# All of W_conv_out in fp32r parts, and the small parts ahead of the weights' parts

**Profiler page.** One profiled execution on the slowest core, in us unless ns is written; L12 is line 12 of the kernel. 1 busy time (PEld: TensorE's weight loads), 2 busy tenths in 40 slices (PEclk: granted clock), 3 DMA queues, 4 the chain that ended last, 5 costly groups with the idle time before them and its releaser, 6 DMA issues.

```text
span 422.6 us, 5702 instructions; the slowest of 8 cores (421.9 to 422.6 us)
## 1 busy us (share of the span) xinstructions
PE 415.0 (98%) x2029; PEld 343.8 (81%) x2029; DVE 310.8 (74%) x439; ACT 269.8 (64%) x387; POOL 8.3 (2%) x9
## 2 busy tenths in 40 slices
PE   8999999999999999999999999999999999999996
PEld 5778888888888888888898988987587888888885
DVE  2859655555555545544888899899899999999991
ACT  3757544544544444536977765678578998888770
POOL 0000000000000000000000101101000000000000
PEclk9999999999999999999999999999999999999999
DMA  8999999966668676475999999999999999999910
GB/s 205 317 325 332 336 311 333 308 206 186 178 178 224 192 199 197 146 216 156 304 293 319 323 292 313 251 343 327 343 318 331 333 330 298 329 335 328 311 45 25
DMA packets 30988, 112.34 MB, mean 266 GB/s; under 512 B 3568, under 2 KB 3568, under 8 KB 30960
## 3 DMA queue, kind: packets, MB, share of 16 engines
q1 hardware_dynamic: 30528, 110.90, 83.9%
q10 hardware_dynamic: 432, 1.08, 1.2%
HBM read 111.44 MB, written 0.52 MB: 265 GB/s over the span
## 4 chain that ended last, share of the span: by engine, by line
PE 87%; DMA 5%; DVE 4%; ACT 2%; issue 1%; SPq 1%; ACTq 0%; DVEq 0%
PE bank L373 25%; PE bank L377 25%; PE bank L374 25%; PE bank L396 7%; DMA x<-x_rows 5%; PE bank L410 4%; DVE w_lo L985 2%; PE bank L542 1%; ACT w_hi L682 1%; SPq L343 1%; PE bank L518 1%; PE bank L519 0%; ACT k_hi L846 0%; SPq L322 0%; DVE prob L1212 0%
## 5 line engine op out<-in xcount | busy, mean ns | idle before, releaser
L985 DVE TENSOR_TENSOR w_lo<-raw,w_hi 128x1024 fp32r<-128x1024 f32 x156 | 190.2, 1239 | 38.3 <-ACT w_hi L682 36.6
L682 ACT ACTIVATE w_hi<-raw 128x1024 fp32r<-128x1024 f32 x152 | 159.7, 1061 | 85.8 <-PE bank L377 82.2
L373 PE MATMUL bank<-w_hi,h 128*128 128x512 f32 (+1 forms) x344 | 135.5, 396 | 1.5 <-DVE h L993 1.0
L374 PE MATMUL bank<-w_hi,h 128*128 128x512 f32 (+1 forms) x344 | 132.2, 386 | 0.0
L377 PE MATMUL bank<-w_lo,h 128*128 128x512 f32 (+1 forms) x344 | 96.9, 386 | 0.0
L373 PEld LDWEIGHTS bank<-w_hi,h 128*128 128x128 f32 x344 | 64.9, 189 | 15.2 <-DVE h L993 2.1
L377 PEld LDWEIGHTS bank<-w_lo,h 128*128 128x128 f32 x344 | 63.3, 188 | 14.4 <-DVE w_lo L985 1.5
L374 PEld LDWEIGHTS bank<-w_hi,h 128*128 128x128 f32 x344 | 65.0, 189 | 11.7
L374 PE MATMUL bank<-w_hi,g_lo 128*128 128x512 f32 x172 | 67.0, 389 | 0.0
L373 PE MATMUL bank<-w_hi,g_hi 128*128 128x512 f32 x164 | 64.8, 395 | 0.0
L377 PE MATMUL bank<-w_lo,g_hi 128*128 128x512 f32 x164 | 47.0, 389 | 0.0
(11 more groups left out here) (127 smaller groups left out, 271.2 us busy)
## 6 DMA issues: line engine op xcount, KB each, us to landing
raw<-w_slabs SPq DMA_DIRECT2D x168, 512.0 KB, 10.7
g_land<-w_slabs SPq DMA_DIRECT2D x24, 512.0 KB, 13.2
h_land<-w_slabs SPq DMA_DIRECT2D x10, 512.0 KB, 10.9
raw<-w_pieces SPq DMA_DIRECT2D x3, 768.0 KB, 10.8
x<-x_rows SPq DMA_DIRECT2D x2, 512.0 KB, 19.1
x<-biases ACTq DMA_DIRECT2D x2, 512.0 KB, 9.2
raw<-first SPq DMA_DIRECT2D x2, 384.0 KB, 4.9
out<-x SPq DMA_DIRECT2D x2, 256.0 KB, 2.1
```

What stands on the lines that cost most here:

```text
L373: pe.matmul(dst, hi, w_hi[:, slot, cols], start=first, stop=False)
L374: pe.matmul(dst, lo, w_hi[:, slot, cols], start=False, stop=False)
L682: nc.scalar.activation(w_hi[:, ring(p), :], raw_piece(p), ACT.Copy).then_inc(hi_made, 1)
L985: nc.vector.tensor_tensor(lo, raw_piece(p), hi, ALU.subtract).then_inc(lo_made, 1)
```

**Timings so far.**

| | before |
|---|---|
| median of 3 runs | 423.78 us (423.55 to 424.79) |
| profiled execution: its own time | 424.35 us |
| its span, slowest core | 422.6 us (all cores 421.9 to 422.6) |
| granted clock of the cores | 0.998 to 1.0 |
| TensorE busy (PE) | 415.0 us, 98% |
| TensorE weight load (PEld) | 343.8 us, 81% |
| VectorE busy (DVE) | 310.8 us, 74% |
| ScalarE busy (ACT) | 269.8 us, 64% |
| GpSimd busy (POOL) | 8.3 us, 2% |
| read from HBM | 111.44 MB, 265 GB/s over the span |

**Task.**

```python
def causal_depthwise_conv(z, w):
    S = z.shape[1]
    zp = jnp.pad(z, ((0, 0), (CONV_K - 1, 0), (0, 0)))
    y = zp[:, 0:S] * w[0]
    for k in range(1, CONV_K):
        y = y + zp[:, k:k + S] * w[k]
    return y
...
def reference(x, ffn1_norm, ffn1_w_gate, ffn1_w_up, ffn1_w_down, mix_norm, w_in, conv_w,
              q_norm, k_norm, sinks, w_conv_out, w_attn_out, w_branch_gate, b_branch_gate,
              w_out, ffn2_norm, ffn2_w_gate, ffn2_w_up, ffn2_w_down):
    B, S = x.shape[0], x.shape[1]
    for l in range(DEPTH):
        x = x + FFN_RESIDUAL * swiglu(rms_norm(x, ffn1_norm[l]), ffn1_w_gate[l], ffn1_w_up[l], ffn1_w_down[l])

        h = rms_norm(x, mix_norm[l])
        p = h @ w_in[l]
        c0 = 3 * CONV_WIDTH
        gb, gc, vc = jnp.split(p[..., :c0], 3, axis=-1)
        q = p[..., c0:c0 + ATTN_WIDTH].reshape(B, S, N_Q_HEADS, HEAD_DIM)
        k = p[..., c0 + ATTN_WIDTH:c0 + ATTN_WIDTH + KV_WIDTH].reshape(B, S, N_KV_HEADS, HEAD_DIM)
        v = p[..., c0 + ATTN_WIDTH + KV_WIDTH:].reshape(B, S, N_KV_HEADS, HEAD_DIM)

        y_conv = (gb * causal_depthwise_conv(gc * vc, conv_w[l])) @ w_conv_out[l]

        q = rms_norm(q, q_norm[l])
        k = rms_norm(k, k_norm[l])
        y_attn = sliding_window_attention(q, k, v, sinks[l]) @ w_attn_out[l]

        g = jax.nn.sigmoid(h @ w_branch_gate[l] + b_branch_gate[l]).reshape(B, S, N_BRANCHES, D_MODEL)
        merged = g[:, :, 0] * y_conv + g[:, :, 1] * y_attn
        x = x + merged @ w_out[l]

        x = x + FFN_RESIDUAL * swiglu(rms_norm(x, ffn2_norm[l]), ffn2_w_gate[l], ffn2_w_up[l], ffn2_w_down[l])
    return x
```

**Patch.**

`whole` no longer names the four pieces of W_conv_out, so they get both parts like the rest. The second half of the convolution's result (`y32`) is split too, by ScalarE and VectorE, into `g_hi`. In the lists of ScalarE and VectorE the parts of keys, probabilities and merging are put ahead of the weights' parts of the same piece, the keys are turned one piece earlier, VectorE's `merge(0)` stands ahead of the weights' part, and the four sigmoids come 2 to 4 pieces later. Which places in SBUF a piece lands in is recomputed from when each place becomes free.

```diff
--- before.py
+++ after.py
@@ -88,7 +88,7 @@
 
     if CONVP <= p < YC:
         return PLAN[p - CONVP][0] in ("C", "v")
-    return YC + PPC <= p < YA
+    return False
 
 
 SPLIT = [p for p in range(PIECES) if not whole(p)]
@@ -110,7 +110,7 @@
 B_MULT_AT = {AT["v", 4 * c + 3] + 3: c for c in range(2)}
 GATE_AT = {AT["gate", PPC * c + PPC - 1] + 1: c for c in range(4)}
 
-TURN_KEYS_AT = CONVP + 6
+TURN_KEYS_AT = CONVP + 5
 S0, STEP = CONVP + 9, 8
 SCORE_AT = {S0 + STEP * g: g for g in range(GROUPS)}
 TURN_AT = {S0 + STEP * g + 7: g for g in range(GROUPS)}
@@ -149,7 +149,7 @@
 
 PLACES = landing_places()
 G_LAST = max(p for p, (place, _) in PLACES.items() if place[0] == "g")
-SIGMOID_AT = {YC - 1: 0, YC: 1, YC + 1: 2, YC + 2: 3}
+SIGMOID_AT = {YC + 1: 0, YC + 3: 1, YC + 4: 2, YC + 6: 3}
 
 
 def block_program(nc, x_rows, first, pieces0, pieces, table, vectors, biases, out):
@@ -308,6 +308,11 @@
 
             return (g_hi, g_lo, start) if start < PART else (g2_hi, g2_lo, start - PART)
 
+        def y_halves(c):
+
+            q, at = (g_lo, N) if c == 0 else (g_hi, 0)
+            return q[:, at:at + N], q[:, N - at:2 * N - at]
+
         def group(g):
 
             return g % 2, 4 * (g // 2), g % 2
@@ -594,6 +599,11 @@
                     channels(p, kind, i)
 
 
+            def y_parts(k, b):
+                hi, lo = y_halves(k // 4)
+                at = k % 4 * P
+                return hi[:, at:at + P], lo[:, at:at + P]
+
             for i in range(2 * PPC):
                 between(YC + i)
                 kk, c, j = i // PPC, i // 2 % 2, i % 2
@@ -604,17 +614,9 @@
 
                     pe.wait_ge(y_ready, 2)
                 k0 = 4 * kk + 2 * j
-                if kk == 0:
-
-                    if i == 0:
-                        pe.wait_ge(y_split, 1)
-                    panel_piece(YC + i, k0, [((3, 6)[c], 1)], KT,
-                                lambda k, b: (g_lo[:, N + k * P:N + (k + 1) * P], g_lo[:, k * P:(k + 1) * P]))
-                    continue
-                raw_w = raw_piece(YC + i)
-                whole_products(YC + i, [(bank[:, (3, 6)[c], :], y32[:, k * P:(k + 1) * P],
-                                         raw_w[:, (k - k0) * N:(k - k0 + 1) * N], k == 0, k == KT - 1)
-                                        for k in (k0, k0 + 1)])
+                if c == 0 and j == 0:
+                    pe.wait_ge(y_split, kk + 1)
+                panel_piece(YC + i, k0, [((3, 6)[c], 1)], KT, y_parts)
 
             def turn_merged(c):
                 pe.wait_ge(merged, c + 1)
@@ -858,9 +860,12 @@
                     act.wait_ge(b_turned, c)
                 nc.scalar.activation(b_cols, bank[:, B_BANKS[c], :], ACT.Copy).then_inc(b_read, 1)
 
-            def conv_hi():
-                act.wait_ge(y_ready, 1)
-                nc.scalar.activation(g_lo[:, N:2 * N], y32[:, 0:N], ACT.Copy).then_inc(y_hi, 1)
+            def conv_hi(c):
+                act.wait_ge(y_ready, c + 1)
+                if c:
+
+                    act.wait_ge(y_split, 1)
+                nc.scalar.activation(y_halves(c)[0], y32[:, c * N:(c + 1) * N], ACT.Copy).then_inc(y_hi, 1)
 
             def exps(g):
                 kv, t0, buf = group(g)
@@ -891,8 +896,6 @@
                     o_hi_part(WEIGH_AT[p])
                 if p - 2 in SCORE_AT:
                     exps(SCORE_AT[p - 2])
-                if p in TURN_AT:
-                    probs_hi_part(TURN_AT[p])
 
             def sigmoid(c):
                 act.wait_ge(gate_read, c + 1)
@@ -909,16 +912,21 @@
                     kv_read()
                 if p in B_READ_AT:
                     b_rows(B_READ_AT[p])
+
+                if p == TURN_KEYS_AT:
+                    k_hi_part()
+                if p in TURN_AT:
+                    probs_hi_part(TURN_AT[p])
+                if p == YA + PPC + 2:
+                    merged_hi(0)
                 split_hi(p + AHEAD)
                 if p == CONVP:
                     square_root(2, 20)
                     q_hi_part(1)
-                if p == TURN_KEYS_AT:
-                    k_hi_part()
                 if p - 1 in CONV_AT:
                     tap0(CONV_AT[p - 1])
-                if p - 2 in B_MULT_AT and B_MULT_AT[p - 2] == 0:
-                    conv_hi()
+                if p - 2 in B_MULT_AT:
+                    conv_hi(B_MULT_AT[p - 2])
                 attention(p)
                 if p - 1 in GATE_AT and GATE_AT[p - 1] == 1:
 
@@ -926,8 +934,6 @@
                     load_bias(1, 6)
                 if p in SIGMOID_AT:
                     sigmoid(SIGMOID_AT[p])
-                if p == YA + PPC + 2:
-                    merged_hi(0)
 
             def h2_hi(k):
                 act.wait_ge(x_turned, 3 + k // 4)
@@ -1191,9 +1197,10 @@
                 y = y32[:, c * N:(c + 1) * N]
                 nc.vector.tensor_tensor(y, bank[:, 6, :], y, ALU.mult).then_inc(y_ready, 1)
 
-            def conv_lo():
-                dve.wait_ge(y_hi, 1)
-                nc.vector.tensor_tensor(g_lo[:, 0:N], y32[:, 0:N], g_lo[:, N:2 * N].bitcast(F32), ALU.subtract)\
+            def conv_lo(c):
+                dve.wait_ge(y_hi, c + 1)
+                hi, lo = y_halves(c)
+                nc.vector.tensor_tensor(lo, y32[:, c * N:(c + 1) * N], hi.bitcast(F32), ALU.subtract)\
                   .then_inc(y_split, 1)
 
             def maximum(g):
@@ -1249,8 +1256,6 @@
                     maximum(SCORE_AT[p - 1])
                 if p - 3 in SCORE_AT:
                     inverse(SCORE_AT[p - 3])
-                if p - 1 in TURN_AT:
-                    probs_lo_part(TURN_AT[p - 1])
                 if p - 1 in WEIGH_AT:
                     o_lo_part(WEIGH_AT[p - 1])
 
@@ -1289,28 +1294,30 @@
                     kv_sums()
                 if p in GATE_AT:
                     gate(GATE_AT[p])
+                if p == YA + PPC:
+                    merge(0)
+                if p == YA + PPC + 3:
+                    merged_lo(0)
+                if p == TURN_KEYS_AT + 1:
+                    k_lo_part()
+                if p - 1 in TURN_AT:
+                    probs_lo_part(TURN_AT[p - 1])
                 weights(p)
                 if p == CONVP:
                     v_lo_part()
                     norm_keys()
                     q_lo_part(1)
-                if p == TURN_KEYS_AT + 1:
-                    k_lo_part()
                 if p - 1 in CONV_AT:
                     conv_u(CONV_AT[p - 1])
                 if p - 2 in CONV_AT:
                     conv_taps(CONV_AT[p - 2])
                 if p in B_MULT_AT:
                     times_b(B_MULT_AT[p])
-                if p - 4 in B_MULT_AT and B_MULT_AT[p - 4] == 0:
-                    conv_lo()
+                if p - 4 in B_MULT_AT:
+                    conv_lo(B_MULT_AT[p - 4])
                 attention(p)
                 if p in (YA - 2, YA):
                     conv_branch((p - YA + 2) // 2)
-                if p == YA + PPC:
-                    merge(0)
-                if p == YA + PPC + 2:
-                    merged_lo(0)
 
             def h2_lo(k):
                 h_lo(2, k, bank[:, 6 - k // 4 * 2 + k % 4 // 2, k % 2 * P:(k % 2 + 1) * P], slice(1, 2), 2)
```

**Outcome.** The kernel now needs 0.51% more time.

| | before | after |
|---|---|---|
| median of the runs | 423.78 us (7 runs, 423.54 to 424.79) | 425.62 us (7 runs, 425.41 to 428.29) |
| ratio | | 1.0051, 95% interval 1.0036 to 1.0066 |
| profiled execution: its own time | 424.35 us | 425.41 us |
| its span, slowest core (all cores) | 422.6 us (421.9 to 422.6) | 423.6 us (422.8 to 423.6) |
| TensorE busy, matmuls | 415.0 us, 2029 | 413.8 us, 2037 |

What follows compares the result with a forecast made beforehand. The prediction took TensorE to bound the kernel, busy for 415.0 of 422.6 us. Its terms, -1.4 - 0.6 + 1.15 + 0.5 = about -0.35 us, or -0.6 us with shorter waits, gave 423.2 us, range 421.9 to 424.6 us.

Steps and rivals of the forecast that it cites:

- Four whole pieces as split pieces save TensorE 1.4 us: In W_conv_out, four whole pieces take near 6.85 us of TensorE, split ones 5.45 us: 1.4 us less.
- Turning the keys earlier saves 0.59 us: The stretch with the keys has 0.59 us without TensorE work; an earlier turn, parts ahead, should remove it.
- The wait ahead of the last weighing grows by 1.15 us: Piece 120's split stands ahead of the last probabilities' parts; TensorE's 0.81 us wait for them grows by 1.15 us.
- A wait of 0.5 us ahead of piece 120, for the convolution's second half: Before piece 120, TensorE waits some 0.5 us for two splits and the convolution's new part on VectorE.
- After that VectorE is short of its lead but not behind, and catches up in W_attn_out and W_out: Behind W_conv_out, VectorE lacks its lead of four pieces and regains it in W_attn_out and W_out; no time added.
- a little off the waits: A little less of either wait, ahead of the last weighing or piece 120: -0.6 us instead of about -0.35 us.
- The other outcome that the prediction named: VectorE's lead not recovered before W_attn_out, later parts late, about 425.4 us; chance of slower by over 0.3%: 0.16.

**Why the prediction was wrong.**

The prediction was 423.2 us, a little faster than before; the kernel took 425.62 us, outside its range. The main cause: between about 285 and 323 us VectorE's list, not TensorE's, sets the pace, and the change adds 5.1 us of work to that list (four splits of 1.13 us and a part of 0.6 us). The list had some 2 us of pauses there, 0.8 us of them while it waited for TensorE's plain float32 products, and took them up; most of the rest came out at the end. Leaving out two of the four added subtractions took 2.10 us off the stretch from the turn of the queries near 213 us to the last matmul (207.47 to 205.37 us), as much as VectorE saves by it; the whole change had added 2.00 us (205.47 to 207.47 us).

VectorE's rows show the same 2 us. Before, core 3, with the start of the stretch and every pause of over 0.2 us:

```profile
213.71 0.60 PE L410 MATMUL bank<-cst,sil 128*128 128x128 f32 x4
...
287.40 0.73 DVE L1185 SCALAR_TENSOR_TENSOR y<-cv,vec,y 128x128 f32<-128x128 f32 x2
...
293.55 1.23 DVE L985 TENSOR_TENSOR w_lo<-raw,w_hi 128x1024 fp32r<-128x1024 f32 x1 [0.45 <-ACT w_hi L682]
295.01 0.69 DVE L1241 TENSOR_TENSOR g_lo<-bank,g_hi 64x512 fp32r<-64x512 f32 x1 [0.24 <-ACT g_hi L886]
...
299.19 0.75 DVE L1269 SCALAR_TENSOR_TENSOR sil<-bank,rs,sil 128x512 f32<-128x512 f32 x1 [0.38 <-PE bank L396]
...
302.62 0.75 DVE L1269 SCALAR_TENSOR_TENSOR sil<-bank,rs,sil 128x512 f32<-128x512 f32 x1 [0.41 <-PE bank L396]
...
305.15 2.59 DVE L985 TENSOR_TENSOR w_lo<-raw,w_hi 128x1024 fp32r<-128x1024 f32 x2 [0.64 <-ACT w_hi L682]
...
323.08 0.68 DVE L1083 SCALAR_TENSOR_TENSOR x<-bank,x 128x512 f32<-128x512 f32 x1
```

After, core 1, where the stretch starts at 212.90 us and no pause is left between these rows:

```profile
286.37 0.73 DVE L1191 SCALAR_TENSOR_TENSOR y<-cv,vec,y 128x128 f32<-128x128 f32 x2
...
324.29 0.68 DVE L1089 SCALAR_TENSOR_TENSOR x<-bank,x 128x512 f32<-128x512 f32 x1
```

From `y` to `x` the list took 35.68 us and now takes 37.92, 2.24 more. It starts 0.22 us earlier in the stretch (73.47 us behind the turn of the queries, before 73.69), so VectorE comes to `x`, which TensorE turns next, 2.02 us later.

Step by step, in the stretch from the turn of the queries to the last matmul:

- *Four whole pieces as split pieces save TensorE 1.4 us.* Right in size. With the four subtractions cut to 16 columns, TensorE went from the last weighing to the turn of the merged rows in 16.02 us instead of 17.45, 1.43 us less. In the changed kernel new waits took most or all of it: that segment took 17.30 us on the four cores that kept the full clock and 17.61 us on the four whose clock fell.
- *Turning the keys earlier saves 0.59 us.* It saved 0.47 us up to the turn of the last probabilities (73.50 to 73.03 us). With the changed order alone the end moved by only 0.06 us, since nearly all of it was lost again behind that.
- *The wait ahead of the last weighing grows by 1.15 us.* It grew by 1.38 us, from 0.81 to 2.19 us; the segment by 1.37 us. The added split makes 1.05 us of the growth: with the four subtractions cut the wait was 1.14 us.
- *A wait of 0.5 us ahead of piece 120, for the convolution's second half.* TensorE's timeline shows 0.31 us of idle time, and the first matmul starts 0.46 us later than it would without one.
- *After that VectorE is short of its lead but not behind, and catches up in W_attn_out and W_out.* This is the step that failed. VectorE had 11.05 of 12 us busy there before (303 to 315 us), so its room was under 1 us, against 3 us or more of backlog. It came late to the merged rows (TensorE idle for 0.54 us, their turn 0.70 us late) and to their lo part (0.60 us idle). The segment from the first to the second turn of the merged rows grew by 0.96 us on the cores at the full clock, and the next one, to the turn of x, by 0.30 us. Together that is 1.96 us where the forecast sum had nothing.

Measured sum, on the cores at the full clock: -0.47 us (keys) + 1.37 (weighing) - 1.43 (four pieces) + 0.58 (wait ahead of piece 120, with the slower start behind it) + 0.70 + 0.96 + 0.30 = +2.01 us. The forecast sum, -0.6 + 1.15 - 1.4 + 0.5 = -0.35 us, had each of its four terms within 0.25 us of these, and left out the last three. The forecast took a little off the waits and so came to 423.2 us; they came out larger. The other outcome that the prediction named, that VectorE does not recover its lead and the time is 425.4 us, is what happened, and it got too small a chance: 0.16 for all times more than 0.3% slower. That its 425.4 us is so near to 425.62 is in part luck: it let half of 3.2 us (5.2 us added, 2 us saved) come through, and no row shows a half.

The better reading of the same profile is a sum over the other engine's list. VectorE was busy for 14.55 of 15 us from 275 to 290 and for 22.5 of 25 us from 290 to 315. With 5.1 us added against about 2.1 us of pauses (0.45, 0.24, 0.38, 0.41 and 0.64 us in its timeline), and 0.2 us gained at its start from the earlier keys, the estimate is an end 2.8 us later, whatever TensorE saves. It moved by 2.0 us, because the old list had 0.8 us more of room than these five pauses: 5.1 us were added and it grew by 2.24.

The strongest rivals fall by runs. The changed order alone, without the splits, left the stretch at 205.41 us (before: 205.47). The splits alone, in the old order, took 207.81 us, and the whole kernel 1.0082 of the time before. With the last probabilities' part moved ahead of one added split, the longest wait fell from 2.19 to 1.07 us, the next one grew from 0.31 to 1.44 us, and the stretch stayed at 207.49 us (207.47): the place of a single part does not matter when VectorE's sum is the limit. ScalarE's four more splits and the new landing places stayed in the run with four subtractions cut, which took 0.9985 of the time before (interval 0.9975 to 0.9994). The lower granted clock that four cores show behind the wait of 2.19 us is not the cause either: they took 207.43 to 207.48 us, the four at the full clock 207.42 to 207.49.

The run with four subtractions cut also corrects a second belief, that TensorE's saving would come through once the added splits are gone. It reached only 0.55 us below the kernel before. With the subtractions of W_attn_out's first four pieces cut as well the stretch fell to 204.25 us, 1.22 below. So even then part of TensorE's saving had been lost to VectorE's old work. The 0.3 us by which the segment up to the turn of x had grown stayed even there. TensorE waits 0.18 us for VectorE's `x` in it, and VectorE has no pause from 300.56 us until after that, so its list is the likely cause; no run took work from it in W_out, and that is not shown.

The price of one subtraction could be read ahead: the mean of 128x1024 took 1.24 us, 1.13 us from start to start. The Trainium skill, "VectorE: DVE Perf Modes", section "The TRN2 errata", gives the fp32 `tensor_tensor` add as (N+151)/0.96 ns for N elements. For 1024 that is 1.22 us, an estimate by that page for a subtraction; the trace agrees with its 1.22 us in most rows.

**What to carry to other kernels.**

When work moves from the busiest engine to another, add up the other engine's list in that stage, with its pauses, before counting the saving: TensorE showed a single wait of 0.81 us here, while VectorE was busy for 97% of one stretch and 90% of the next, and the 5.1 us that were added more than filled its pauses. A lead of a few pieces delays such a debt and does not pay it; look at the next stage for the idle time to pay with. And when one wait is large, move it before blaming it: if the end stays, as here, look at the sum of the list.

**What was not expected of the hardware.**

Four of the eight cores (0, 2, 5 and 6) fell to half the granted clock behind the wait of 2.2 us, and four kept the full one behind the same wait. Core 0 and core 1 after the change, by stretches of 2 us:

```profile
294.00:296.00 2.00, 2.00 (x6) 1.52 (x6) 2.00 (x3) 1.22 (x2) 0.00 (x0) 0.50 1.05 356
```

```profile
294.00:296.00 2.00, 1.81 (x8) 1.14 (x7) 2.00 (x4) 1.85 (x4) 0.00 (x0) 1.00 0.98 330
```

0.50 is 1.2 of 2.4 GHz; a matmul of 512 columns then starts every 0.43 us instead of 0.227. The wait of 0.81 us in the kernel before did this on no core, nor did those of 1.07 and 1.44 us in the run with the probabilities first. The Trainium skill, "TensorE: Matmul & The Clock Gate", section "What's actually happening", has these two rates, the lower after idling; the trace agrees on the rates.

In the changed kernel it cost nothing: cores 0, 2, 5 and 6 took 207.43 to 207.48 us for the stretch from 213 us to the end, the others 207.42 to 207.49. With the splits alone, in the old order, six cores fell behind a wait of 3.1 us; they took 207.67 to 207.96 us, the two others 207.68 and 207.74, so there it cost some of them up to 0.3 us. On core 0 the waits of 0.31 and 0.54 us were gone and that of 0.60 us was 0.31, since TensorE came later to where VectorE would have held it. Time lost on an engine that would wait anyway does not add, as long as it is no more than the wait.
